# Other handoff, overlap and landing times in the model that orders the queues of a two-layer hybrid decoder trunk

### What does this kernel compute?

```python
# D_MODEL 1024, BATCH 8, SEQ 4096, DEPTH 2, D_FF 4096, EPS 1e-6
def reference(x, c, ada_w, ada_b, norm_mix_g, norm_ffn_g, w_in0, conv_w, conv_b, hg_lb, hg_gain, w_out0,
              w_in1, b_in1, gm_ln_g, gm_ln_b, gm_ws, gm_bs, w_out1, w_ff1, w_ff2, final_g):
    lower_bounds = jnp.cumsum(jax.nn.softmax(hg_lb, axis=0), axis=0)
    for layer in range(2):
        sh1, sc1, g1, sh2, sc2, g2 = ada_modulation(c, ada_w[layer], ada_b[layer])   # silu(c) @ w + b
        h = rmsnorm(x, norm_mix_g[layer]) * (1.0 + sc1) + sh1
        if layer == 0:                       # 3584 columns: 7 parts of 512
            p = jnp.einsum('bsd,de->bse', h, w_in0[0])
            a_b, a_c, a_h, b_q, b_f, b_i, b_g = jnp.split(p, IN0_SPLITS, axis=-1)
            y_a = short_conv_mixer(a_b, a_c, a_h, conv_w[0], conv_b[0])      # a_b * conv3(a_c * a_h)
            y_b = hgrn2_mixer(b_q, b_f, b_i, b_g, lower_bounds[0], hg_gain[0])  # 4 heads, state 128x128, chunks of 64
            y = jnp.einsum('bse,ed->bsd', jnp.concatenate([y_a, y_b], axis=-1), w_out0[0])
        else:                                # gelu, layernorm of v, 128x128 causal mixing of positions, u * mixed
            z = jax.nn.gelu(jnp.einsum('bsd,de->bse', h, w_in1[0]) + b_in1[0])
            y = spatial_gating_mixer(z, gm_ln_g[0], gm_ln_b[0], gm_ws[0], gm_bs[0])
            y = jnp.einsum('bse,ed->bsd', y, w_out1[0])
        x = x + g1 * y
        h = rmsnorm(x, norm_ffn_g[layer]) * (1.0 + sc2) + sh2
        hid = jnp.square(jax.nn.relu(jnp.einsum('bsd,df->bsf', h, w_ff1[layer])))
        x = x + g2 * jnp.einsum('bsf,fd->bsd', hid, w_ff2[layer])
    return rmsnorm(x, final_g)
```

### Which lines change?

Four things in the model change, and nothing else. An ACT or DVE instruction leaves its engine free for the next one 0.06 or 0.085 us before its result is there (at most half of its cost). The one handoff time of 0.12 us is replaced by one for each pair of engines, 0.1 to 0.17 us, with 0.15 us for the pairs not listed, and 0.1 us after any DMA. A handoff inside ACT or inside DVE counts 0.17 us, one between matmuls 0.0 as before. A DMA lands 4.0 us (SP's queue) or 5.0 us (POOL's) after its bytes have passed, where it was 2.0 us for both. The same handoff constant, now 0.15 us, is also added before a PSUM bank counts as free.

```diff
-    SEM_LAT = 0.12
+
+    TAIL = {"pe": 0.0, "act": 0.06, "dve": 0.085, "pool": 0.0, "sp": 0.0}
+    SEEN = {("pe", "pe"): 0.0, ("pe", "act"): 0.15, ("pe", "dve"): 0.11, ("act", "act"): 0.17, ("dve", "dve"): 0.17,
+            ("act", "dve"): 0.1, ("dve", "act"): 0.1, ("act", "pe"): 0.145, ("dve", "pe"): 0.145}
+    SEM_LAT = 0.15
+    LANDS = {"pool": 5.0, "sp": 4.0}
     SWITCH = 40
...
                 dma_free[q] = s + o.nbytes / 233e3
-                end = dma_free[q] + 2.0
+                end = dma_free[q] + self.LANDS[q]
             else:
                 end = start + o.cost
-                free[q] = end
+                free[q] = end - min(self.TAIL[q], 0.5 * o.cost)
...
                         po = ops[p]
-                        lat = 0.0 if (po.q == x.q and x.q == "pe") else self.SEM_LAT
+                        lat = 0.1 if po.dsem is not None else self.SEEN.get((po.q, x.q), self.SEM_LAT)
                         if po.end + lat > r:
                             r = po.end + lat
```

### What does the profiler show before the change?

The page is one execution under the profiler, slowest core; times in us unless marked ns, Lnnn a source line. Parts: engine busy times, 40 slices in busy tenths (PEclk is TensorE's granted clock), DMA queues, the critical chain, the costliest instruction groups (busy, mean ns, idle before and its releaser), DMA issues.

```text
span 2886.1 us, 41008 instructions; the slowest of 8 cores (2863.7 to 2886.1 us)
## 1 busy us (share of the span) xinstructions
PE 2753.2 (95%) x14271; PEld 1272.4 (44%) x14271; DVE 1393.4 (48%) x2573; ACT 1273.8 (44%) x2023; POOL 81.4 (3%) x99
## 2 busy tenths in 40 slices
PE   2889999998999999999998999998999999999998
PEld 1444444444444444444443444443444444444443
DVE  1576888885323233233231777764435335345243
ACT  2676877785213223233232777643324324224232
POOL 1000000001000000000000000000000000000000
PEclk8999999998999999999999999999999999999999
DMA  9774444468734042141247575669011011011000
GB/s 175 110 159 120 128 132 132 125 131 171 138 69 88 1 88 67 22 88 38 47 105 127 172 224 171 205 167 197 9 59 59 1 59 59 1 59 59 1 30 30
DMA packets 198155, 275.88 MB, mean 96 GB/s; under 512 B 11456, under 2 KB 93120, under 8 KB 197952
## 3 DMA queue, kind: packets, MB, share of 16 engines
q1 hardware_dynamic: 107344, 198.81, 21.3%
q0 software_dynamic: 90608, 74.45, 18.6%
HBM read 280.56 MB, written 67.11 MB: 120 GB/s over the span
## 4 chain that ended last, share of the span: by engine, by line
PE 84%; DMA 7%; ACT 3%; issue 2%; DVE 2%; SPq 0%; POOL 0%; DVEq 0%; ACTq 0%; POOLq 0%
PE ps L429 84%; DMA sb_arena<-ada_w 4%; ACT sb_arena L433 2%; DMA sb_arena<-xs 2%; DMA sb_arena<-x 1%; DVE sb_arena L442 1%; DVE sb_arena L439 1%; ACT sb_arena L435 1%; ACT L339 1%; DMA xs<-sb_arena 0%; SPq L453 0%; POOL sb_arena L453 0%; DVE sb_arena L688 0%; PE ps L720 0%; DVEq L337 0%
## 5 line engine op out<-in xcount | busy, mean ns | idle before, releaser
L429 PE MATMUL ps<-sb_arena 128*128 128x512 bf16 (+3 forms) x13185 | 2694.2, 366 | 43.1 <-DVE sb_arena L439 12.1
L429 PEld LDWEIGHTS ps<-sb_arena 128*128 128x128 bf16 (+1 forms) x13185 | 1223.4, 98 | 1481.6 <-issue 96.5
L439 DVE TENSOR_TENSOR sb_arena<-sb_arena 128x512 bf16<-128x512 bf16 (+4 forms) x1224 | 658.2, 549 | 781.8 <-ACT sb_arena L433 734.0
L433 ACT ACTIVATE sb_arena<-ps 128x512 bf16<-128x512 f32 (+2 forms) x705 | 413.3, 596 | 1120.3 <-PE ps L429 1078.8
L442 DVE SCALAR_TENSOR_TENSOR sb_arena<-ps,sb_modc,sb_arena 128x512 f32<-128x512 f32 x384 | 287.1, 749 | 522.4 <-PE ps L429 470.0
L433 ACT ACTIVATE sb_arena<-sb_arena 128x512 f32<-128x512 f32 (+4 forms) x720 | 382.7, 562 | 248.4 <-DVE sb_arena L439 78.4
L435 ACT ACTIVATE sb_arena<-sb_arena,sb_modc,sb_s1c 128x512 bf16<-128x512 f32 x256 | 200.6, 808 | 110.6 <-DVE sb_arena L439 92.5
L339 ACT ACT_TABLE_LOAD x116 | 148.8, 1283 | 2.1
L439 DVE TENSOR_TENSOR sb_arena<-ps,sb_arena 128x512 f32<-128x512 f32 (+1 forms) x128 | 87.1, 682 | 26.8 <-PE ps L429 26.2
L442 DVE SCALAR_TENSOR_TENSOR sb_arena<-sb_arena,sb_vcol 128x512 f32<-128x512 f32 x128 | 90.8, 745 | 13.3 <-ACT sb_arena L433 10.9
L442 DVE SCALAR_TENSOR_TENSOR sb_arena<-sb_arena,ps 128x128 f32<-128x128 f32 x256 | 86.8, 340 | 14.1 <-PE ps L429 7.3
(11 more groups left out here) (39 smaller groups left out, 241.3 us busy)
## 6 DMA issues: line engine op xcount, KB each, us to landing
sb_arena<-xs SPq DMA_DIRECT2D x192, 256.0 KB, 4.8
sb_arena<-x SPq DMA_DIRECT2D x160, 256.0 KB, 4.3
xs<-sb_arena SPq DMA_DIRECT2D x128, 256.0 KB, 4.8
sb_arena<-xs SPq DMA_DIRECT2D x64, 512.0 KB, 5.5
sb_arena<-w_ff POOLq DMA_DIRECT2D x32, 1024.0 KB, 21.4
sb_arena<-ada_w POOLq DMA_DIRECT2D x48, 512.0 KB, 7.9
xs<-sb_arena SPq DMA_DIRECT2D x32, 512.0 KB, 2.9
out<-sb_arena SPq DMA_DIRECT2D x32, 512.0 KB, 2.9
```

Source lines behind the costliest of these rows:

```text
L429: return e.matmul(out, lhsT, rhs, start=start, stop=stop, skip_group_check=skip)
L433: f = lambda e: e.activation(out=out, in_=in_, func=func, scale=scale)
L439: return P.op(q, lambda e: e.tensor_tensor(out=out, in0=in0, in1=in1, op=op), reads, writes, cost)
```

### What were the times without the change?

| | before |
|---|---|
| time, median of 3 runs (lowest to highest) | 3171.49 us (2885.14 to 3415.89) |
| profiled execution: its time; its span | 2887.66 us; 2886.1 us (slowest core; the quickest 2863.7) |
| PE busy | 2753.2 us, 95% of the span |
| DVE busy, ACT busy, POOL busy | 1393.4 us (48%), 1273.8 us (44%), 81.4 us (3%) |
| chain of work that ended last | PE 84%, DMA 7%, ACT 3%, issue 2%, DVE 2% |
| mean granted TensorE clock of the cores | 0.982 to 0.991 |

### What happened to the run time?

Run time went up by 1.1%.

The change made the kernel slower: 1.0114 times the kernel before, 95% interval [1.0087, 1.0142]. Runs not disturbed by a lower granted clock of a whole die took 2915.18 to 2927.76 us, against 2881.59 to 2902.86 us before; the medians of all runs are 2923.88 and 2894.85 us. The profiled execution took 2919.41 us, its spans are 2894.1 to 2917.8 us.

What follows compares the result with a forecast made beforehand. TensorE was taken to bound the kernel. From 2885.14 us, a third of 36.1 us of ACT and DVE waits (12 us) comes back, DMA waits stay, a few us of clock may follow: 2873 us, range 2848 to 2902 us.

Steps and rivals of the forecast that it cites:

- That TensorE bounds the kernel: In four stretches where the change can act most, TensorE was taken as busy 240.09 of 256 us to 390.87 of 400.
- the gain: After 144 us, TensorE waits 20.4 us for ACT and 15.7 us for DVE; a third, 12 us, was expected back.
- The view of the landing times: Loads' landing modelled at 4.0 us instead of 2.0 was said to move towards the trace's 4.8 us median for mixers' tiles.
- So the matmuls' time stays: Across the kernel, no instruction is shortened or removed by intent, so only TensorE's waits for other engines could be returned.
- The way to the other side: First mixer: a worse greedy order adds one 8.0 us wait in each of eight tiles, ending at 2949 us; 0.05 slower by over 2%.
- the prediction's four stretches: Where the change can act most: TensorE busy 240.09 of 256 us, 388.23 of 400, 390.87 of 400, 337.67 of 350; 48 us idle.

### Why was the prediction wrong?

The prediction was 2873 us, 12 us faster, with 2902 us as the upper bound; the kernel became 1.14% slower, at about 2918 us (1.0114 times 2885.14). The main cause of the measured outcome is the order of the queues in the first mixer: letting the model count ACT and DVE as free 0.06 and 0.085 us before their results are there made an order in which TensorE waits seven times a tile, 0.3 to 0.8 us each, for short chains through ACT and DVE. A steady tile went from 72.25 to 78.6 us. At equal work the stage loses 24.5 us of the kernel's 33.2, read on three cores whose die kept its clock. With the first mixer alone ordered by the old constants and all the rest new, the kernel took 1.0028 [0.9991, 1.0065] times the old time.

- **That TensorE bounds the kernel, and that the change acts through the order alone, held.** TensorE is busy for 95% of the span before and after, and the instructions are the same but for six table loads on ACT.
- **The failing step was the gain: "of 36.1 us of waits for ACT and DVE I expect a third back".** It took constants that are meant to be nearer to the chip for an order that is nearer to the best. The same two groups of waits grew to 48.5 us on the same core. A greedy pick uses the constants only to see which operations are ready; correcting one of them while another stays wrong by more need not improve the picks.
- **It weighed the wrong part.** The prediction sized the change by the handoffs, which move by 0.02 to 0.05 us, concluded that many places in the queues would not move at all, and left the overlap out of the sum. In the orders that the two programs build, 342 of the 547 places of TensorE's queue in the first mixer hold another operation than before, and 566 of the 740 of ACT's. The overlap alone, put into the old kernel, made it 1.0152 [1.0125, 1.0179] times as long; the change without it took 1.0016 [0.9959, 1.0074], no difference that can be told. That sets and clears the blame in two different surroundings, and a third agrees: with overlap and handoffs but the old landing time the kernel took 1.0135 [1.0096, 1.0175]. These are three slow orders with the overlap and two without it that are not; that the overlap makes a slow order beside any other constants is not shown, and the run with cheaper short matmuls below speaks against it.
- **The view of the landing times held, by a loose comparison.** The prediction set the 4.0 us of the model, counted from the last byte, beside a measured 4.8 us that is counted from the issue. Counted alike, the model gives these loads of 256 KB 3.5 us with the old constant and 5.5 us with the new one, so it does come nearer. For the pieces of the modulation weights on POOL's queue it goes away from the measured 7.9 us: 7.4 us with the old constant, 10.4 us with the new one. Yet there it paid. With the old landing time put back TensorE waits 14.3 us for these weights after 144 us on the slowest core, and with the new one not at all on that of the kernel after; the first channel mixer gains 7.2 us on the kernel before, and 0.6 us with the old landing time. The entry of the second mixer loses 10.7 us, and 2.7 us with the old landing time, so little is left of it.
- **"So the matmuls' time stays" failed in a small part.** In the steady tile PE's busy time rose from 71.5 to 74.0 us with the same work. Behind two waits the granted clock fell to 0.59 for 3.5 us; tiles without that fall took 77.1 us, with PE busy for 72.7, where those with it took 78.6. What made the other 1.1 us of busy time stays open.
- **The way to the other side was named, but mis-sized.** The prediction priced one more wait of 8.0 us in each of eight tiles, 64 us, and gave 5% to a loss over 2%. It came as seven waits of 0.3 to 0.8 us, 4.6 us of idle time a steady tile, plus the clock: 24.5 us over the stage and 33 over the kernel, where the range ended 17 us above the old time. (Two figures on the way were read loosely, and nothing hangs on them: the idle time in the prediction's four stretches adds up to 49 us, not 48, and 366 to 381 ns is the recorded mean of one matmul, where a group of eight takes 1.74 us.)
- **Why the model could not see it.** It charges TensorE for a steady tile 37 groups of 1.73 us, four heads of 3.45 us and two modulation pieces of 0.55 us, 78.9 us, while the trace has 71.5 us of work: a head's short matmuls take about 1.5 us, not 3.45. In the model's own replay TensorE has no idle time at all from 200 to 600 us, in the kernel before as in the kernel after, so the chains look covered when they are not. With those charges cut to 2.15 us a head and the whole change kept, the replay shows some idle time there (1.6 us), on the chip idle time fell from 4.6 to about 2 us a tile or less, and the kernel to 0.9993 [0.9983, 1.0004] of the old time. This is one set of costs and one order: that the model now weighs the waits is the likeliest reading, and that it drew a luckier order is not excluded.
- **The two extra table loads are a part of it, of a size that stays open.** Issuing two of the eight loads of a tile twice in the old order, with nothing moved, cost 2.2 to 3.3 us a tile where the clock held. But the order with cheaper short matmuls has as many loads as the slow one and waits little, and the old kernel with the overlap alone is as slow with no more loads in all than before (116). What a load costs hangs on where it stands; which of the 6.3 us is owed to the two loads in the new order was not tried apart, nor was the overlap of ACT apart from that of DVE.

### What carries over to other kernels?

When a kernel's order comes from a model, compare the model's busy time of the limiting engine with the trace stage by stage before refining handoffs: an engine that is charged 78.9 us for 71.5 us of work can hide waits up to the difference. A more exact constant in a greedy order is not by itself a gain but a new order; forecast it with a range on both sides that leaves room for several short waits in every repeated tile. To find the cause of such a change, set one steady tile beside one steady tile, on cores with the same granted clock, then give the old constants back to one stage.

### What did the runs show of the hardware?

An ACT table load of 1.28 us can cost its full length on an engine that is busy for 57.6 of 72.25 us: two repeated loads raised the tile by 2.2 to 3.3 us, and TensorE's waits for ACT in the tile shown rose from 0.4 to 2.8 us. And two short waits can be followed by a lower clock of TensorE: behind two waits of 0.77 us, with short matmuls between them, the granted clock fell to 0.59 over the next 3.5 us in the tile shown. It is not so every time: 20 of 28 steady tiles of the same order show such a fall, and 8 do not.
